# Feed-forward up product as seven block products, all block sums on VectorE

### What is the reference?

```python
for i in range(2):
    ...
    h = layer_norm(DN_ALPHA * x + m, ln1_g[i], ln1_b[i])
    f = jnp.square(jax.nn.relu(h @ mlp_w1[i])) @ mlp_w2[i]
    e = jax.nn.sigmoid(h @ ple_w_gate[i]) * (p[i] @ ple_w_proj[i])
    x = layer_norm(DN_ALPHA * h + f + e, ln2_g[i], ln2_b[i])
...
mod = jax.nn.silu(c.astype(F32)) @ w_ada + b_ada
```

### Which lines change?

From the third round on (`UP_SEVEN`, rounds 2 to 15) the up product is a 2x2x2 block product in seven block products, each of four 128x128x128 products. The down products run two rounds behind and are placed between the up products, where ScalarE copies the corner block (`x`) out of the bank three times. VectorE makes all sums of blocks, those of the up product and those of the down product, and joins the parts of the up product; GpSimd makes none any more. The 16 steps of `w_ada` are placed one by one between these sums in VectorE's order.

```diff
+UP_SEVEN = tuple(range(2, FF_PAIRS))
...
+                def product(dst, lhs, rhs, first=False):
+                    for k in range(4):
+                        ins = mul(dst, lhs[:, k, :], rhs[:, k, :], first and k == 0, False, skip_group_check=True)
+                    return ins
+
+                def hidden_and_down(q):
+
+                    x, z, y1, y = regions(ff_bank(l))
+                    t1, t2, t3, t4 = UP_T
+                    s1, s2, s4 = UP_S[q % 2]
+                    n = up_at(l, q)
+                    product(x, up_block(l, q, 0, 0), h_block(0, 0), True).then_inc(sems["corner_full"], 1)
+                    down(q - 2, range(0, 1))
+                    pe.wait_ge(sems["corner_read"], 3 * n + 1)
+                    product(z, up_block(l, q, 1, 0), h_block(1, 0))
+                    pe.wait_ge(sems["sums_ready"], n + 1)
+                    product(y, s1, t1)
+                    product(x, s2, t2).then_inc(sems["corner_full"], 1)
+                    down(q - 2, range(1, 2))
+                    pe.wait_ge(sems["corner_read"], 3 * n + 2)
+                    product(y1, s4, h_block(1, 1))
+                    product(x, up_block(l, q, 0, 1), t3).then_inc(sems["corner_full"], 1)
+                    down(q - 2, range(2, 3))
+                    pe.wait_ge(sems["corner_read"], 3 * n + 3)
+                    product(x, up_block(l, q, 1, 1), t4).then_inc(sems["ff_full"], 1)
+                    down(q - 2, range(3, 7))
...
-                    pe.wait_ge(sems["ff_act"], FF_PAIRS * l + q + 1)
-                    pe.wait_ge(sems["asum_ready"], FF_PAIRS * l + q + 1)
+                    pe.wait_ge(sems["ff_act"], 2 * (FF_PAIRS * l + q + 1))
+                    pe.wait_ge(sems["asum_ready"], 2 * (FF_PAIRS * l + q + 1))
...
                 for q in range(1, FF_PAIRS):
                     hidden(q)
-                    down(q - 1)
+                down(FF_PAIRS - 2)
                 down(FF_PAIRS - 1)
...
+            def ada(l, m):
+
+                k, h = divmod(m, 2)
+                dve.wait_ge(sems[f"ada_loaded{h}"], 16 * (KT * l + k + 1))
...
+            def up_sums(l, q):
+
+                s, u = SLOT_AT[f"mlp{l}"][2 * (q % 4 // 2)]
+                dve.wait_ge(slot_full[s], loaded(u, q // 4))
+                a11, a12, a21, a22 = (up_block(l, q, kb, h) for h in range(2) for kb in range(2))
+                s1, s2, s4 = UP_S[q % 2]
+                v.tensor_tensor(s1, a21, a22, ALU.add)
+                stepped(v.tensor_tensor(a21, a11, a21, ALU.subtract))
+                stepped(v.tensor_tensor(s2, s1, a11, ALU.subtract))
+                v.tensor_tensor(s4, a12, s2, ALU.subtract).then_inc(sems["sums_ready"], 1)
+
+            def weight_sums(l, q):
...
+                b11, b12, b21, b22 = down_blocks(s, q)
+                t1, t2, t4 = WSUM[q % 2]
+                stepped(v.tensor_tensor(t1, b12, b11, ALU.subtract))
+                v.tensor_tensor(b12, b22, b12, ALU.subtract)
+                stepped(v.tensor_tensor(t2, b22, t1, ALU.subtract))
+                v.tensor_tensor(t4, t2, b21, ALU.subtract).then_inc(sems["asum_ready"], 1)
+
+            def row_sums(l, q):
+
+                if q >= 2:
+                    dve.wait_ge(sems["down_done"], FF_PAIRS * l + q - 1)
+                dve.wait_ge(sems["ff_act"], 2 * (FF_PAIRS * l + q + 1))
+                a11, a12, a21, a22 = ff_blocks(q)
+                s1, s2, s3, s4 = (ASUM[q % 2][:, r, :] for r in range(4))
+                v.tensor_tensor(s1, a21, a22, ALU.add)
+                stepped(v.tensor_tensor(s3, a11, a21, ALU.subtract))
+                stepped(v.tensor_tensor(s2, s1, a11, ALU.subtract))
+                v.tensor_tensor(s4, a12, s2, ALU.subtract).then_inc(sems["asum_ready"], 1)
+
+            def up_joined(l, q):
...
+                stepped(v.tensor_tensor(FF[:, f0, :], c[:, 0:2 * P], rest[:, 0:2 * P], ALU.add))
+                v.tensor_tensor(FF[:, f0 + 1, P:S], c[:, 2 * P:3 * P], rest[:, 2 * P:3 * P], ALU.add)
+                v.tensor_tensor(FF[:, f0, P:S], FF[:, f0, P:S], rest[:, 2 * P:3 * P], ALU.add).then_inc(sems["ff_joined"], 1)
+
+            def feed_forward(l):
+
+                token_sums()
+                up_sums(l, 2)
+                for q in range(FF_PAIRS):
+                    if q in UP_SEVEN:
+                        up_joined(l, q)
+                    if q == 1:
+                        ada(l, 0)
+                        ada(l, 1)
+                    if 1 <= q < FF_PAIRS - 1:
+                        ada(l, q + 1)
+                    if q and q + 2 in UP_SEVEN:
+                        up_sums(l, q + 2)
+                    row_sums(l, q)
+                    weight_sums(l, q)
...
                 for q in range(FF_PAIRS):
...
+                    if q in UP_SEVEN:
+                        corner(q, 0)
+                        if q - 1 in UP_SEVEN:
+                            squared(q - 1)
+                        corner(q, 1)
+                        corner(q, 2)
+                        act.wait_ge(sems["ff_full"], FF_PAIRS * l + q + 1)
+                        f(UP_REST[q % 2], ff_bank(l)[:, P:4 * P], ACT.Copy)
+                        f(ff_tile(q)[:, 2 * P:3 * P], ff_bank(l)[:, 0:P], ACT.Relu).then_inc(sems["ff_read"], 1)
...
-            def down_sums(l):
-                weight_sums(l, 0)
-                for q in range(FF_PAIRS):
-                    row_sums(l, q)
-                    if q + 1 < FF_PAIRS:
-                        weight_sums(l, q + 1)
```

More of the change, by code:

```diff
@@ L237, in nxt, with up_at, corners_at @@
         return self.seen[name]
+def up_at(l, q):
+    return len(UP_SEVEN) * l + UP_SEVEN.index(q)
+def corners_at(g):
+    return 3 * DEPTH * len(UP_SEVEN) + 2 * g
 def seven_at(l, p):
@@ L252, in sums_at @@
 def sums_at(l, p=None):
-    return 4 * (len(SEVEN) + 1) * l + (0 if p is None else 4 * (SEVEN.index(p) + 1))
+    return DEPTH * len(UP_SEVEN) + 4 * (len(SEVEN) + 1) * l + (0 if p is None else 4 * (SEVEN.index(p) + 1))
 USE_AT, _n = {}, 0
@@ L369, in build @@
             "norm_in", "norm_sum", "norm_mean", "norm_centered", "norm_sq", "presummed", "norm_var", "norm_std", "norm_scaled", "norm_out",
-            "ff_full", "ff_read", "ff_act", "asum_ready", "down_done", "combined", "down_turned", "kr_rope", "kr_spread", "q_roped",
-            "c_sig", "ada_loaded0", "ada_loaded1", "ada_summed", "mod_done", "rot_in", "rot_tables", "swapped",
+            "ff_full", "ff_read", "ff_act", "ff_joined", "asum_ready", "down_done", "combined", "down_turned", "kr_rope", "kr_spread", "q_roped",
+            "ada_loaded0", "ada_loaded1", "ada_summed", "mod_done", "rot_in", "rot_tables", "swapped",
             "ahead_in", "g_sig", "ret_kq", "ret_norm", "head_var", "head_std",
@@ L482, in ff_blocks, with up_block @@
             return FF[:, f0, 0:P], FF[:, f0 + 1, 0:P], FF[:, f0, P:S], FF[:, f0 + 1, P:S]
+        def up_block(l, q, kb, h):
+            W = ring[SLOT_AT[f"mlp{l}"][2 * (q % 4 // 2)][0]][:, :].rearrange("p (k n) -> p k n", k=KT)
+            c = (2 * (q % 2) + h) * P
+            return W[:, 4 * kb:4 * kb + 4, c:c + P]
         def sel(t, g, tt):
@@ L489, in build @@
         WS = [[k4(flat(YB[:, 6 * b + 2 * r:6 * b + 2 * r + 2, :])) for r in range(3)] for b in range(2)]
+        UP_T = [k4(flat(R[:, 2 * r:2 * r + 2, :])) for r in range(4)]
+        UP_S = [[k4(flat(t)) for t in (xT[:, 0:2, :], xT[:, 2:4, :], SQ[:, 4:6, :])],
+                [k4(flat(t)) for t in (xT[:, 4:6, :], xT[:, 6:8, :], SQ[:, 6:8, :])]]
+        UP_CORNER = [small_w[:, 0:3 * P], hsum3[:, 0:3 * P]]
+        UP_REST = [small_w[:, 3 * P:6 * P], flat(stat[:, :, :])[:, 0:3 * P]]
         CORNERS = [small_w[:, 640:1024], flat(stat[:, :, :])[:, 0:384]]
@@ L1101, in hidden @@
                         pe.wait_ge(sems["ff_read"], FF_PAIRS * l + q)
+                    if q in UP_SEVEN:
+                        hidden_and_down(q)
+                        return
                     W = slot(s, KT)
@@ L1109, in hidden, with down @@
                     ins.then_inc(sems["ff_full"], 1)
-                def down(q):
+                def down(q, part=range(7)):
                     if q == 0:
@@ L1124, in down @@
                     s1, s2, s3, s4 = (ASUM[q % 2][:, r, :] for r in range(4))
-                    for o, lhs, rhs in zip(corners(l), (a11, a12, s4, a22, s1, s2, s3), (b11, b21, b22, t4, t1, t2, t3)):
+                    products = list(zip(corners(l), (a11, a12, s4, a22, s1, s2, s3), (b11, b21, b22, t4, t1, t2, t3)))
+                    for m in part:
+                        o, lhs, rhs = products[m]
                         ins = mul(o[:, :], lhs, rhs, q == 0, q == FF_PAIRS - 1, skip_group_check=True)
-                    ins.then_inc(sems["down_done"], 1)
+                    if m == 6:
+                        ins.then_inc(sems["down_done"], 1)
                 hidden(0)
@@ L1353, in seven_products @@
                         pe.wait_ge(sems["sums_ready"], sums_at(l, p) + 2)
```

(81 more changed lines are left out.)

### What does the profiler show before the change?

How to read it: one execution, slowest core, us unless ns; L and a number is a source line. 1 busy time by engine, 2 the same in 40 slices (tenths; PEclk the granted TensorE clock), 3 DMA queues, 4 the chain that set the end, 5 groups by cost and what they waited for, 6 DMA issues and landing times.

```text
span 2375.1 us, 30964 instructions
## 1 busy us (share of the span) xinstructions
PE 2250.5 (95%) x13454; PEld 1516.2 (64%) x13454; DVE 737.4 (31%) x1301; ACT 411.4 (17%) x845; POOL 523.9 (22%) x451
## 2 busy tenths in 40 slices
PE   9999999999999999999988888899999998888887
PEld 8776676686668899888333333378998863333333
DVE  5533224524216755523100000055753221000001
ACT  3320112620103331211000000033112020000001
POOL 2387622257752045000000000012530000000000
PEclk9999999999999999999999999999999999999999
DMA  7377732358751442349999999953332799999998
GB/s 278 109 309 285 304 133 86 129 193 339 303 217 65 138 143 90 107 168 400 425 428 428 428 428 428 416 212 114 121 136 97 283 409 427 427 428 428 428 427 317
DMA packets 136850, 654.76 MB, mean 276 GB/s; under 512 B 9864, under 2 KB 15112, under 8 KB 108168
## 3 DMA queue, kind: packets, MB, share of 16 engines
q1 hardware_dynamic: 136712, 652.72, 69.0%
HBM read 651.64 MB, written 1.05 MB: 275 GB/s over the span
## 4 chain that ended last, share of the span: by engine, by line
PE 73%; DMA 21%; DVE 3%; ACT 1%; issue 1%; SPq 0%; POOL 0%; DVEq 0%; ACTq 0%
PE bank L798 72%; DMA ring<-in_w_exp_up 11%; DMA PRGT<-in_w_exp_up 5%; DMA PRGT<-in_w_exp_down 3%; DMA PRGT<-in_w_exp_gate 1%; ACT R L3378 1%; PE bank L1428 0%; DVE sm L2174 0%; POOL PRGT L3476 0%; SPq L712 0%; DMA ring<-in_hy_w_in 0%; ACT SQ L3418 0%; PE bank L984 0%; DVE PRGT L2652 0%; DVE PRGT L2168 0%
## 5 line engine op out<-in xcount | busy, mean ns | idle before, releaser
L798 PE MATMUL bank<-hT,ring 128*128 128x256 f32 (+1 forms) x2912 | 607.8, 367 | 0.0
L798 PEld LDWEIGHTS bank<-hT,ring 128*128 128x128 f32 x2912 | 521.5, 190 | 81.5 <-issue 15.3
L798 PE MATMUL bank<-PRGT,R 128*32 128x512 f32 x1120 | 278.7, 612 | 27.8 <-DMA PRGT<-in_w_exp_up 16.7
L798 PE MATMUL bank<-ring,R 128*32 128x512 f32 (+1 forms) x992 | 251.2, 587 | 39.0 <-DMA ring<-in_w_exp_up 23.2
L3590 POOL TENSOR_TENSOR SQ<-xT 128x512 f32<-128x512 f32 x4 | 4.2, 1057 | 1187.9 <-DVE xT L2927 1187.7
L798 PE MATMUL bank<-PRGT,ring 128*128 128x256 f32 (+6 forms) x1328 | 223.0, 359 | 0.4 <-ACT PRGT L3133 0.4
L798 PE MATMUL bank<-PRGT,SQ 128*32 128x512 f32 (+2 forms) x864 | 194.6, 530 | 14.4 <-ACT SQ L3418 12.2
L798 PEld LDWEIGHTS bank<-PRGT,ring 128*128 128x128 f32 (+3 forms) x1328 | 186.4, 175 | 32.0 <-issue 3.0
L798 PEld LDWEIGHTS bank<-PRGT,R 128*32 128x32 f32 x1120 | 75.6, 112 | 191.7 <-issue 191.2
L798 PEld LDWEIGHTS bank<-ring,R 128*32 128x32 f32 (+1 forms) x992 | 69.9, 114 | 168.3 <-issue 168.0
L798 PE MATMUL bank<-ring,SQ 128*32 128x512 f32 (+2 forms) x640 | 167.7, 519 | 8.5 <-ACT SQ L3418 8.3
(11 more groups left out here) (427 smaller groups left out, 2491.7 us busy)
## 6 DMA issues: line engine op xcount, KB each, us to landing
PRGT<-in_w_exp_gate SPq DMA_DIRECT2D x42, 2048.0 KB, 31.9
ring<-in_w_exp_up SPq DMA_DIRECT2D x36, 2048.0 KB, 31.9
ring<-in_mlp_w SPq DMA_DIRECT2D x32, 2048.0 KB, 8.9
PRGT<-in_w_exp_down SPq DMA_DIRECT2D x30, 2048.0 KB, 30.9
PRGT<-in_w_exp_up SPq DMA_DIRECT2D x28, 2048.0 KB, 32.1
PRGT<-in_w_ada SPq DMA_DIRECT2D x32, 1536.0 KB, 12.4
ring<-in_w_exp_down SPq DMA_DIRECT2D x24, 2048.0 KB, 33.6
ring<-in_w_exp_gate SPq DMA_DIRECT2D x22, 2048.0 KB, 32.1
```

What stands on the lines that cost most here:

```text
L798: return mm(o, lhsT=lhsT, rhs=rhs, start=first, stop=last, **kw)
```

### How fast was the old version?

| | before |
|---|---|
| time, median of 3 | 2377.9 us |
| span of the profiled execution | 2375.1 us |
| PE busy | 2250.5 us, 95% |
| DVE busy | 737.4 us, 31% |
| ACT busy | 411.4 us, 17% |
| POOL busy | 523.9 us, 22% |
| PE's share of the chain that ended last | 73% |

### What was expected?

The prediction took TensorE to bound both feed-forward stages: 2377.9 us less 15.7 saved over 28 rounds plus 23.1 of waits at the stage starts gives 2385.3. It forecast 2385 us, 2372 to 2396 in 8 of 10 cases.

### What happened to the run time?

Run time stayed within half a per cent, up by 0.42%.

The kernel after the change took 2387.3 us (median of 5 runs, 2386.9 to 2388.4), the kernel before on the same chip 2377.1 us: a ratio of 1.0042, 95% interval 1.003 to 1.0055. It is 10.3 us slower.

What follows compares the result with a forecast made beforehand.

Steps and rivals of the forecast that it cites:

- TensorE is the pace-setter of these stages: In both feed-forward stages TensorE never idles and sets the pace, with rounds of 12.9 us; the other engines wait.
- The saving per round: In each of 28 feed-forward rounds the new up product costs about 6.3 us instead of 6.9, saving about 0.56 us.
- seven eighths: The new up product costs about 6.3 us, from blocks of eight at 0.90 us, not this fraction of 6.9.
- VectorE fits into a round, narrowly: In a steady feed-forward round VectorE's sums, joins and one w_ada step take about 11.3 us against TensorE's 12.3.
- The stall: At each stage's start TensorE waits for second down product's sums behind three w_ada steps: 11 us first stage, 12 second.
- The prediction's sum of +7.4: Over the whole kernel, 15.7 us saved and 23.1 us of waits added take 2377.9 to 2385.3 us.

### Why was the prediction right, and which of its terms were off?

The prediction was 2385 us, slower; 2387.3 us was measured. It held that the up product in seven block products saves TensorE time in every round, and that one stall at the start of each stage gives back more than that. Both were so.

**The main cause.** The kernel became 10.3 us slower because TensorE stops once in each feed-forward stage, for 9.4 us in the first and 10.2 us in the second, for block sums of round 1 that VectorE makes behind three `w_ada` steps. The third of these steps waits for a load that can only start when the first step has freed its buffer: it started at 152.71 in the trace, the twelve sums behind it ended at 162.5, and TensorE had wanted the result since 153.2. With the sums of round 1 and the down product's sums of round 2 put ahead of the steps, and nothing else changed, the kernel took 2363.0 us, 24.3 us less than with the change as it was made and 0.6% less than before; the waits for these sums shrank to 0.9 us in the first stage and to none in the second.

**TensorE is the pace-setter of these stages: right.** Before the change no wait of TensorE is listed in either stage and its rounds are 12.91 us. After it, the rounds behind the stall are 12.26 us, with no long wait.

**The saving per round: right in kind, a little small.** The prediction took 0.56 us, from 0.90 us for eight instructions of 128 columns elsewhere in the kernel. The rounds became 0.65 us shorter, 18.2 us over 28 rounds in place of 15.7. It was right not to count on seven eighths: the up product went from 6.90 to 12.26 - 6.01 = 6.25 us, which is 0.91 of it. An instruction of 256 columns takes 6.90/32 = 0.216 us, one of 128 columns 6.25/56 = 0.112 us, more than half.

**VectorE fits into a round, narrowly: right.** About 11.3 us against 12.3 was the estimate. In the eleven rounds behind the stall of the first stage VectorE was busy for 8.8 to 11.5 us of TensorE's 12.26 us, 10.3 on average, so the estimate was about 1 us too high. In the order with the sums first it was busy for up to 11.98 us of a round while it made up for the late start, and TensorE never waited for it above 0.9 us. So VectorE's load is not the cause; the place of the steps in its order is.

**The stall: right in cause and place, too large as a wait.** The sums of the first stage were ready at 162.5, where 162.9 was predicted, but TensorE came at 153.2 and not at 151.8, and waited 9.4 us and not 11. Of the 1.4 us that TensorE came later, 0.94 us are its wait for the bank, told below. In the second stage it waited 10.2 us and not 12. That VectorE does not take a later sum before a step that waits for its load is what the rows show: VectorE idled 2.42 us ahead of the step of 152.71, the first sum stands right behind it at 156.04, and with the same sums put ahead of the steps they were made earlier. The Trainium skill says the same, in "PSUM — Partial Sum Buffer", section "Engine vs sequencer instructions": the queues of ScalarE, VectorE and GpSimd are strictly first in, first out.

**Two terms were missing.** First, the third up product waits for ScalarE to empty the single bank, since no down product stands between the second and the third up product any more: from the start of the second to that of the third passed 7.94 us, where the plain up product took 7.00 us before, so 0.94 us a stage. Second, the clock. TensorE was granted the full 2.4 GHz before the stop; it stood for 9.4 us, and then ran for 6.5 us at a mean of 0.54 of that, near the level of 1.2 GHz. Round 3 took 24.76 us: the normal 12.26, the wait of 9.39 and 3.1 us more; in the second stage 25.31 us (537.65 to 562.96), so 2.8 us more. It stood still before the clock fell, and it was working when the clock rose again. The Trainium skill describes this in "TensorE: Matmul & The Clock Gate", section "What's actually happening": the slower clock is the default, and activity lifts it. The traces here agree as far as they go: full clock up to the stop, 0.54 after it, and 1.00 again from 169.12 on, while TensorE worked.

**The sum as it came out.** Saving 28 x 0.65 = -18.2; waits +19.6; clock +5.9; third up product +1.9; together +9.2 us. The two stages grew by 4.4 + 4.9 = 9.3 us. The remaining 1.1 us of the profiled executions' 10.4 lie outside them, most of it behind the second stage, and no run was made for them. The prediction's sum of +7.4 came close by luck as well, because its errors nearly cancel: waits counted 3.5 us too long and a saving 2.5 us too small against 7.8 us for the clock and the third up product that it left out.

**Was it the move of the sums itself?** Not by itself. With the up product left plain, the sums on VectorE and the down products two rounds behind (but each whole behind an up product), the kernel took 2381.0 us against 2377.6 for the kernel before, and waited 0.8 and 0.5 us in each stage. And with only the down product's sums of round 1 put ahead of the steps it took 2373.7 us, with waits of 3.4 and 3.6 us for the up product's sums. The length of the wait follows from two things: how many sums stand ahead of the wanted one behind the steps, and how early TensorE asks. With the plain up product the sums for `down(1)` were ready 2.3 us earlier and TensorE asked for them 6.65 us later, since there the down product stands behind the whole up product. So the stall comes from three things together: the steps ahead of the sums, the up sums between them, and a down product that TensorE reaches after only one of the seven block products. Only the first was taken away alone; a later place for the down product was not run.

### What carries over to other kernels?

When work is moved to an engine that has been idle, ask first what that engine idles on: a step that waits for a load is harmless while nothing stands behind it, and becomes a wait of the whole program once sums for TensorE do. Look at the first rounds by themselves, where no distance between the engines has been built up yet; a sum over steady rounds hides them. Put the steps that wait for loads behind the work that TensorE wants next, or let TensorE ask for it later in its own order (argued from the rows, not run). For a stop of several us count some us more than the stop itself (1.7 to 3.1 here), for the clock.

### What did the runs show of the hardware?

That a stop costs TensorE's clock was not in the prediction. A wait of 0.9 us left the granted clock at 1.00, one of 3.4 us was followed by 6.5 us at a mean of 0.55, and one of 9.4 us by 6.5 us at 0.54: 3.1 us of loss in both cases. In the second stages a wait of 10.2 us cost 2.8 us in clock and one of 3.6 us cost 1.7 us. So the loss does not grow in proportion to the wait. Finer windows of the two first stages show why, for the kernel after the change (first three) and for the one with only the down product's sums ahead of the steps:

```profile
153.25:158.35 5.10, 0.00 (x0) 0.00 (x0) 5.03 (x5) 0.28 (x1) 0.00 (x0) 1.00 0.96 361
158.40:162.64 4.24, 0.00 (x1) 0.03 (x1) 4.10 (x10) 0.00 (x0) 0.00 (x0) 0.50 1.07 414
162.64:168.60 5.96, 5.96 (x22) 4.93 (x23) 5.89 (x7) 1.25 (x3) 0.00 (x0) 0.50 0.48 200
...
155.31:157.70 2.39, 0.00 (x0) 0.00 (x0) 2.35 (x4) 0.00 (x0) 0.00 (x0) 1.00 0.92 347
157.80:158.74 0.94, 0.00 (x1) 0.01 (x1) 0.91 (x3) 0.00 (x0) 0.00 (x0) 0.50 1.00 397
158.74:164.50 5.76, 5.76 (x21) 4.73 (x22) 4.19 (x4) 1.53 (x4) 0.00 (x0) 0.50 1.06 412
```

The clock fell during the stop, and the part of the low stretch that lies within the stop costs nothing: 4.2 us of it in the long wait, 0.9 us in the short one. What costs is the part over which TensorE works again, 6.0 and 5.8 us at half the clock, and that is nearly the same in both. In the second stage of that last kernel the granted clock was still 1.00 up to the end of the 3.6 us stop (539.63) and 0.56 on average from there to 543.40, so less work fell into the low stretch: the 1.7 us.

A shorter wait is not safe either. In the expert layers of the kernel before, which the change does not touch, two groups of 32 instructions of the same shape follow waits of 2.7 us for a load:

```profile
1179.82 7.06 PE L798 MATMUL bank<-ring,R 128*32 128x512 f32 x32 [2.73 <-DMA ring<-in_w_exp_up]
...
1287.79 8.76 PE L798 MATMUL bank<-PRGT,R 128*32 128x512 f32 x32 [2.72 <-DMA PRGT<-in_w_exp_up]
```

The first ran at a granted clock of 1.00, the second at a mean of 0.80 and 1.7 us longer. So the length of a wait alone does not say whether it costs clock. The profile page of the kernel before gives the clock as 9 in all 40 slices, which means 90% or more of full speed and not full speed throughout: its mean over the program is 0.992.
